# Norm weights and the sample's rows spread over partitions by the engines instead of by transfers

**Profile.** One profiled execution on the slowest core, in us unless ns is written; L12 is line 12 of the kernel. 1 busy time (PEld: TensorE's weight loads), 2 busy tenths in 40 slices (PEclk: granted clock), 3 DMA queues, 4 the chain that ended last, 5 costly groups with the idle time before them and its releaser, 6 DMA issues.

```text
span 1810.9 us, 16579 instructions
## 1 busy us (share of the span) xinstructions
PE 1110.1 (61%) x5557; PEld 544.0 (30%) x5557; DVE 1030.4 (57%) x2682; ACT 272.6 (15%) x656; POOL 1084.8 (60%) x1180
## 2 busy tenths in 40 slices
PE   9977999897778889953333377433333334433355
PEld 8974444365654755620000011100000000000001
DVE  5577756457565684765667865565665444444420
ACT  3422343221210332210000000000000001000000
POOL 5334356555456545666756766666666666666663
PEclk9988999899778879986665578766555566556557
DMA  7887899999998999999989999999999999999997
GB/s 241 327 308 258 324 338 377 365 341 344 402 345 310 366 345 391 411 389 376 382 333 358 390 364 383 366 372 371 366 370 370 367 370 372 380 368 370 370 369 274
DMA packets 178652, 643.92 MB, mean 356 GB/s; under 512 B 21728, under 2 KB 21736, under 8 KB 178440
## 3 DMA queue, kind: packets, MB, share of 16 engines
q0 software_dynamic: 156672, 570.49, 81.7%
q1 hardware_dynamic: 21320, 70.28, 10.8%
q10 hardware_dynamic: 576, 2.10, 0.3%
HBM read 637.24 MB, written 5.16 MB: 355 GB/s over the span
## 4 chain that ended last, share of the span: by engine, by line
PE 32%; DVE 21%; POOL 17%; another core or an unknown queue 14%; issue 12%; DMA 1%; ACT 1%; SPq 0%; DVEq 0%; POOLq 0%; ACTq 0%
PE pp L763 14%; POOL ring L721 8%; DVE ring L1239 6%; PE y L1056 5%; PE pp L773 4%; POOL w_ring L721 2%; POOL act_T L721 2%; DVE w_ring L1239 2%; POOL C_sample L721 2%; PE pp L842 2%; DVE act_T L1239 2%; DVE C_sample L1239 1%; POOL keys_T L721 1%; PE pp L1013 1%
## 5 line engine op out<-in xcount | busy, mean ns | idle before, releaser
L721 POOL DMA_INDIRECT ring<-in_u_experts,expert_idx x316 | 304.5, 964 | 281.1 <-issue 79.0
L721 POOL DMA_INDIRECT ring<-in_v_experts,expert_idx_by_token x342 | 329.3, 963 | 219.9 <-remote 90.5
L1239 DVE SCALAR_TENSOR_TENSOR ring<-ring,x_normed 128x1024 f32<-128x1024 f32 x316 | 372.9, 1215 | 134.3 <-DMA ring<-in_u_experts,expert_idx 105.5
L1056 PE MATMUL a<-ring,z_columns 128*32 128x512 f32 x660 | 213.3, 956 | 178.9 <-DMA ring<-in_v_experts,expert_idx_by_token 106.6
L763 PE MATMUL pp<-act_T,w_ring 128*128 128x128 f32 (+2 forms) x1216 | 281.7, 393 | 12.7 <-ACT act_T L1920 4.8
L1056 PE MATMUL y<-ring,z_columns 128*32 128x512 f32 x792 | 229.8, 772 | 77.5 <-DMA ring<-in_v_experts,expert_idx_by_token 49.3
L763 PEld LDWEIGHTS pp<-act_T,w_ring 128*128 128x128 f32 x1216 | 191.4, 203 | 103.4 <-issue 94.4
L1056 PE MATMUL a<-w_ring,z_columns 128*32 128x512 f32 x124 | 77.3, 967 | 78.1 <-DMA ring<-in_v_experts,expert_idx_by_token 48.6
L773 PE MATMUL pp<-w_ring,act_T 128*128 128x128 f32 (+1 forms) x832 | 111.1, 294 | 22.0 <-issue 10.7
L1056 PEld LDWEIGHTS a<-ring,z_columns 128*32 128x32 f32 x660 | 36.8, 146 | 271.6 <-issue 270.8
L773 PEld LDWEIGHTS pp<-w_ring,act_T 128*128 128x128 f32 (+1 forms) x832 | 103.6, 189 | 35.5 <-issue 33.4
(11 more groups left out here) (355 smaller groups left out, 1802.5 us busy)
## 6 DMA issues: line engine op xcount, KB each, us to landing
w_ring<-in_w_all SPq DMA_DIRECT2D x100, 512.0 KB
ring<-in_w_all SPq DMA_DIRECT2D x12, 512.0 KB, 9.6
ring<-in_v_experts,expert_idx_by_token POOLq DMA_INDIRECT x342
ring<-in_u_experts,expert_idx POOLq DMA_INDIRECT x316
x_res<-in_x_prompt SPq DMA_DIRECT2D x4, 512.0 KB, 15.7
C_sample<-in_state_C SPq DMA_DIRECT2D x4, 512.0 KB
out_C_s<-C_sample ACTq DMA_DIRECT2D x4, 512.0 KB
out_y_p<-x_res SPq DMA_DIRECT2D x16, 128.0 KB
```

Of the source, the lines that this page charges most:

```text
L721: pool.indirect_dma_start(out=slot[s], out_offset=None, in_=a["u_experts"] if kind == "u" else a["v_experts"], in_offset=bass.IndirectOffs ...
L1056: ins = pe.matmul(total[low:low + 32, half * 512:(half + 1) * 512], zcols[:, part % 2, lo:lo + 32], rhs, start=False, stop=True, skip_grou ...
L1239: dve.scalar_tensor_tensor(out=slot[s], in0=slot[s], scalar=1.0, in1=xn_now[:, :], op0=ALU.mult, op1=ALU.mult, accum_out=dots[:, part % 4, ...
```

**Timings so far.**

- median of the runs: 1606.88 us
- the profiled execution's own time (its span): 1810.9 us
- TensorE busy: 1110.1 us (61%)
- VectorE busy: 1030.4 us (57%)
- ScalarE busy: 272.6 us (15%)
- GpSimd busy: 1084.8 us (60%)
- moved by the DMA engines: 643.92 MB, 356 GB/s on average
- share of the gathers' queue: 570.49 MB, 81.7% of the 16 engines' span

**Reference program.**

```python
def rmsnorm(x, gain):
    y = x32 * lax.rsqrt(jnp.mean(x32 * x32, axis=-1, keepdims=True) + EPS)
    return (y * gain).astype(x.dtype)

def one_block(xt):                       # xt = rmsnorm(x, norm_ffn)
    q = (xt @ w_query).reshape(blk, PEER_HEADS, PEER_KEY_DIM)
    s1 = jnp.einsum('nhd,hkd->nhk', q[..., :PEER_HALF], k1)
    s2 = jnp.einsum('nhd,hkd->nhk', q[..., PEER_HALF:], k2)
    ...                                  # top 16 of each, top 16 of their sums
    experts = e1 * N_KEYS + e2           # 16 experts for each of 8 heads
    gate = jax.nn.softmax(top_sc, axis=-1)
    act = jax.nn.gelu(jnp.einsum('nd,nhkd->nhk', xt, u_tab[experts]))
    return jnp.einsum('nhk,nhkd->nd', gate * act, v_tab[experts])

x = x + peer_ffn(rmsnorm(x, norm_ffn))
y = rmsnorm(x, norm_final)
```

**Change tried.** Three things that transfers made are made by engines. The third copy of the experts' norm weights (`gains[2]`) is copied by ScalarE from the second. The last norm's weights are loaded on four partitions and spread to 128 by TensorE with a matrix of ones in its first row (`sel`), through the two banks of `pp`, from which ScalarE copies them back. The sample's rows go from `xs` to the four groups of partitions of `xn_now` by eight multiplications with the identity, in TensorE's program in front of pick 216 of v; three copies from SBUF to SBUF and VectorE's copy into PSUM go away.

```diff
+SAMPLE_ROWS_AT = FIRST[0] - LEAD + 4
...
     outputs(1)
+    jobs.extend(("gain_y", half) for half in range(2))
...
             sp.wait_ge(att_done, 5)
-            sp.dma_start(gains[2], a["norm_ffn"].broadcast_to([128, D])).then_inc(ld_gain, 16)
...
             load_w(OUT_1 + 4, Q_1 + 4)
-            sp.wait_ge(xs_ready, 1)
-            for s in range(1, 4):
-                sp.dma_start(xs[NS * s:NS * (s + 1), :], xs[0:NS, :]).then_inc(spread_x, 16)
             load_w(Q_1 + 4, Q_1 + 8)
             sp.wait_ge(out_c, 16 * H)
-            sp.dma_start(gain_y, a["norm_final"].broadcast_to([128, D])).then_inc(ld_gain_y, 16)
+            sp.dma_start(gain_y[0:4, :], a["norm_final"].broadcast_to([4, D])).then_inc(ld_gain_y, 16)
...
+            def sample_rows():
+
+                pe.wait_ge(u_free, FIRST[0])
+                pe.wait_ge(xs_ready, 1)
+                for half in range(2):
+                    for s in range(4):
+                        ins = pe.matmul(xn_now[NS * s:NS * (s + 1), half * 512:(half + 1) * 512], ident[0:NS, 0:NS],
+                                        xs[0:NS, half * 512:(half + 1) * 512], start=True, stop=True, skip_group_check=True)
+                ins.then_inc(xn_ready, 1)
+
+            def final_gain():
+
+                pe.wait_ge(ld_gain_y, 16)
+                for half in range(2):
+                    p = job(("gain_y", half))
+                    pe.matmul(p[:, :], sel[:, 0, :], gain_y[0:4, half * 512:(half + 1) * 512], start=True, stop=True).then_inc(pp_full, 1)
...
                     if at == 0:
                         pe.wait_ge(z_ready, part + 1)
+                    if n == SAMPLE_ROWS_AT:
+                        sample_rows()
...
             for head in HEADS[1]:
                 query_head(1, head)
+            final_gain()
             experts(TOTAL // 4)
...
                 if EO[t] == 0:
-                    dve.wait_ge(ld_gain_y, 16)
+                    for half in range(2):
+                        evacuated(dve, ("gain_y", half))
...
                         dve.wait_ge(rstd2, which + 1)
-                        dve.wait_ge(ld_gain, 16 * (which + 1))
+                        if which == 2:
+                            dve.wait_ge(gain_kept, 1)
+                        else:
+                            dve.wait_ge(ld_gain, 16 * (which + 1))
...
-                    else:
-                        dve.wait_ge(spread_x, 48)
-                        dve.tensor_copy(xn_now[:, :], xs).then_inc(xn_ready, 1)
...
                 if p >= LATE_PARTS:
-                    evacuated(dve, ("score", 1, LAST_SCORE))
+                    for half in range(2):
+                        evacuated(dve, ("gain_y", half))
...
-            dve.wait_ge(ld_gain, 48)
+            dve.wait_ge(gain_kept, 1)
...
             masked(7)
             faded(3)
             keep()
+            act.wait_ge(ld_gain, 32)
+            act.wait_ge(att_done, 5)
+            A(gains[2], gains[1], ACT.Copy).then_inc(gain_kept, 1)
...
             for head in HEADS[1]:
                 query_head(1, head)
+            for half in range(2):
+                filled(act, ("gain_y", half))
+                A(gain_y[:, half * 512:(half + 1) * 512], bank(("gain_y", half))[:, :], ACT.Copy).then_inc(free(("gain_y", half)), 1)
```

More of the change, by code:

```diff
@@ L447, in build @@
         x_sums, sumsq2, rstd2, xn_ready, xs_ready = sem("x_sums"), sem("sumsq2"), sem("rstd2"), sem("xn_ready"), sem("xs_ready")
-        spread_x = sem("spread_x")
+        gain_kept = sem("gain_kept")
         scores_read, picked, picked_v = sem("scores_read"), sem("picked"), sem("picked_v")
```

**After the run.** New time over old: 1.0058, so slower.

The changed kernel takes 1615.89 us (median of eight runs, 1612.33 to 1619.73); the kernel before, run beside it, 1605.97 us. The ratio is 1.0058, with an interval of 1.0046 to 1.0071: by the ratio 9.3 us slower (the medians differ by 9.9 us), where about 2.9 us less had been forecast. The profiled execution spans 1612.9 us.

What follows compares the result with a forecast made beforehand. From the change to the end, the DMA engines were taken as the bound. Moving 1.43 MB less saves 3.5 us at 408 GB/s; about 80%, 2.9 us, off 1606.88 us, with additions at no cost, gave 1604.0 us, between 1600.5 and 1608.0.

Steps and rivals of the forecast that it cites:

- Fewer bytes give up to 3.5 us: DMA queues: 1.43 MB less in norm weights, final weights and sample copies saves 3.5 us at 408 GB/s, as ceiling.
- The two matmuls and the two copies for the last norm's weights take 1 to 2 us each where no one waits: Final weights: two ScalarE copies and two matmuls take 1 to 2 us each, mostly beside the path.
- TensorE is held for 15 us in front of the sample's rows until VectorE has finished the tile, at no cost: Quad at 933.79 us: TensorE held until about 949 us, no cost, as its buffers are wanted some 24 gathers later.
- the 1.7 us forecast as half of a quad of picks: Sample's rows: eight spreading multiplications take half of a 16-matmul quad's 3.30 us, about VectorE's copy of 1.22 us.
- About 80% of the ceiling, as TensorE's order decides in the heads: Stage of the loads: TensorE always busy, its order frees buffers, so about 2.9 us of the saving counts.
- The rival that the prediction named: Sample's rows: 15 us hold empties gather queue, up to 8 us stays, about 1612 us; slower by over 0.2% had 0.13.

Runs made afterwards that it cites:

- the second trace of the kernel before: The kernel before, with no edit, run and traced again: 1610.47 us in one run, with a span of 1608.7 us.

**Why the prediction was wrong.**

The main cause: the last norm's weights, once loaded by a transfer, now come out of TensorE's and ScalarE's programs behind the last query head, 22 us after VectorE asks for them. VectorE waited 22.02 us, GpSimd's gathers stood for 13.12 us of it, and in 30 us the DMA engines moved what 18.7 us at their rate in the long expert stage (419 GB/s) would have moved, a loss of 11.3 us. With only these weights loaded by the transfer again, and the other two parts of the change kept, the kernel took 0.9978 of the time before (0.9967 to 0.9990), against 1.0058 with the whole change: 12.9 us between the two.

- **Fewer bytes give up to 3.5 us.** This step held as far as it was measured. In the long expert stage the gathers are bound by the DMA engines, at a share of 1.03 and 419 GB/s for 600 us on end. The third copy of the experts' norm weights and the sample's rows, 0.92 MB together, are worth 2.2 us at that rate, and the kernel with these two parts alone was 3.5 us faster (1.6 to 5.3 us). Neither of the two was run by itself.
- **The two matmuls and the two copies for the last norm's weights take 1 to 2 us each where no one waits.** This is the step that failed: it put the place of this work at no cost to the total. The lengths were about right, 2.20 us on TensorE for both matmuls and 0.60 us for each copy. But the forecast looked for the length, not for who needs the result and when. The trace of the kernel before had the answer, in VectorE's last norm of the first tile and ScalarE's last copy of a query head (start, duration, what):

```profile
769.73 1.28 DVE L1218 SCALAR_TENSOR_TENSOR x_res<-y,rstd,C_sample 128x1024 f32<-128x1024 f32 x1
...
785.80 0.27 ACT L2124 ACTIVATE region<-pp 32x128 f32<-32x128 f32 x1
```

  The norm began 16 us before that copy did. Work put behind the heads could not be ready in time.
- **Why one early wait stops so much.** In the changed kernel VectorE issues nothing for the 22.02 us, although the dot products behind the norm need none of these weights; they then go through one after the other. The Trainium skill, "PSUM — Partial Sum Buffer", section "Engine vs sequencer instructions", says that VectorE's queue is strictly first in, first out. By that rule a wait holds up all that is behind it, and the trace agrees (22.02 us).
- **TensorE is held for 15 us in front of the sample's rows until VectorE has finished the tile, at no cost.** The cost was right, the picture was not. The hold was read from the execution of 1810.9 us, where TensorE began the four picks of v in question at 933.79 us, ahead of VectorE's copy at 949.95 us. In the second trace of the kernel before, of 1608.7 us, the order is the other way round, by 12.8 us (VectorE's copy, then TensorE at the same picks):

```profile
816.40 1.21 DVE L1234 COPY x_normed<-v_rows 128x1024 f32<-128x1024 f32 x1
...
829.23 3.64 PE L1056 MATMUL a<-ring,z_columns 128*32 128x512 f32 x16 [6.25 <-DMA ring<-in_v_experts,expert_idx_by_token]
```

  So in the changed kernel it was VectorE that waited, for 10.15 us, because TensorE first had to work off the four picks of v ahead, whose rows landed at 822.7 us. The eight multiplications then took 3.63 us (granted clock 0.50), not the 1.7 us forecast as half of a quad of picks: four picks are eight multiplications too, which the trace lists as 16 records. (With the last norm's weights loaded by the transfer, the same eight took 1.92 us, at a granted clock of 1.00.) Meanwhile GpSimd went on issuing, and the DMA engines ran at 419 GB/s. With the sample's rows spread by transfers and copied by VectorE again the kernel took 1.0070 of the time before (1.0052 to 1.0087), no less than with the whole change.
- **About 80% of the ceiling, as TensorE's order decides in the heads.** That TensorE never pauses there was counted against the saved bytes, but not against the new matmuls. With the spread moved three heads forward, so that VectorE found the weights ready, the kernel took 1.0004 of the time before (0.9993 to 1.0016). So 8.7 us of the loss came from the place. The spread and the slower head behind it put off TensorE's next work on v rows by 3.6 us, and GpSimd waited 5.76 us for buffers there instead of 2.15 us; by these traces that ate the saving.
- The rival that the prediction named, a hold of TensorE at the sample's rows that empties the gather queue, came to about 1612 us. That this lies near the result is luck: the wait at the sample's rows cost nothing that was seen.

What stays open: the two parts alone gained 3.5 us where their bytes are worth 2.2 us; the interval holds both. Moving the spread forward is still 4.2 us slower than loading these weights by the transfer, of which the traces explain 2.4 us (3.6 us of waiting less 1.2 us for 0.5 MB). The changed kernel also moves 406 GB/s between 800 and 900 us, at a granted clock of 0.50, where the kernel before shows 417 at 0.65 and the one with the two parts alone 414 at 0.67; what makes the rest of that difference wasn't tried.

**What to carry to other kernels.**

When a transfer is replaced by engine work, look up in the trace when the result is first used, and when the engines that now make it get there in their own programs; a length in microseconds says nothing about that. Read which of two engines comes first from a trace that is about as long as a timed run: here the order had turned round in the longer one. A wait in an engine that frees buffers for a full DMA queue can cost transfer time once the free buffers run out: here 22 us of waiting cost about 13 us, and 10 us cost nothing that was seen. Saving 0.5 MB by 2 us of matmuls didn't pay here, in a stretch where TensorE never pauses.

**What the runs showed of the hardware that was not expected.**

TensorE's granted clock fell while it was busy without a pause. With the spread of the last norm's weights moved three heads forward, TensorE was at 1.00 (2.4 GHz) until 655.5 us and then ran, for 2.23 us, four matmul records that contract over 4 partitions where the heads' contract over 128 (0.89 on average meanwhile). From 657.7 to 660.5 us the granted clock was 0.50 (1.2 GHz); from 661 us it was 1.00 again. The head that ran meanwhile took 9.45 us instead of 8.00 us. In the kernel with these weights loaded by the transfer the granted clock is 1.00 from 650 to 660 us. One trace shows this once; that the narrow contraction brought it about wasn't tested by itself.
